# A state-space scan reordered: x turned two steps ahead, state addition and gate one step later, sample states decayed and summed by group over two steps

## What was changed

The loop of each engine is written anew. x is turned by PE two steps ahead instead of one, and `spread` of the next step comes ahead of both results. `take_state` and `gate` of a step move into DVE's next step, and the decay of the prompt's state into POOL's next step. A sample state's decay becomes four instructions of one group each, and its products and additions are placed in three steps: the product of group 0 in the step of `sample_off`, groups 1 to 3 in the next; the decays and additions of groups 0 to 2 in the step after `sample_off`, and of group 3 in the step after that. Samples 1 and 2 start one step later than before. The products of the samples' own weights (`w_blk`) move from DVE's step 0 to POOL's step 1, `sample_own_y` from step 0 to step 2, and `weights(1)` ahead of DVE's loop; in the prologue PE runs `spread(0)` and `sample_rows` first and `b_turn(0)` last, and `mask_cb(0)` follows the samples' rows on DVE. The squares of the last half are summed after the loop. Of the removed lines only those of the first two parts are shown.

```diff
-        OFF_AT = {0: 0, 1: 1, 2: 2, 4: 3, 5: 4, 6: 5, 8: 6, 9: 7}
+        OFF_AT = {0: 0, 2: 1, 3: 2, 4: 3, 5: 4, 6: 5, 8: 6, 9: 7}
+        OWN_Y = 2
...
+        def off_at(t):
+            return OFF_AT.get(t)
+
+        def own_at(t):
+            return OFF_AT.get(t - 1)
+
+        def late_own_at(t):
+            return OFF_AT.get(t - 2)
 
...
+        uses = [("rows",), ("cb", 0), ("x", 0), ("last",), ("xs",), ("x", 1), ("b", 0)]
         for i in range(N_STEPS):
-            c, g = divmod(i, GROUPS)
-            uses += [("own", own_at(i), q) for q in range(GROUPS)] if own_at(i) is not None else []
-            uses += [("x", i + 1)] if i + 1 < N_STEPS else []
-            uses += [("cb", c + 1)] if g == 3 and c + 1 < QT else []
             uses += [("root", q) for q in range(2)] if i == H0_SPREAD else []
+            uses += [("own", own_at(i), q) for q in (1, 2, 3)] if own_at(i) is not None else []
+            uses += [("cb", (i + 3) // GROUPS)] if (i + 3) % GROUPS == 0 and i + 3 < N_STEPS else []
+            uses += [("x", i + 2)] if i + 2 < N_STEPS else []
+            uses += [("own", off_at(i), 0)] if off_at(i) is not None else []
+            uses += [("own_y",)] if i == OWN_Y else []
             uses += [("state", i)]
             uses += [("root", q) for q in range(2, 4)] if i == H0_SPREAD else []
-            uses += [("b", c + 1)] if g == 3 and c + 1 < QT else []
-            uses += [("own_y",)] if i == 0 else []
+            uses += [("b", (i + 1) // GROUPS)] if (i + 1) % GROUPS == 0 and i + 1 < N_STEPS else []
...
+            x_turn(1)
+            b_turn(0)
+            for t in range(N_STEPS):
+                if t + 1 < N_STEPS:
+                    spread(t + 1)
+                if t == H0_SPREAD:
                     root_spread(0)
                     root_spread(1)
+                if own_at(t) is not None:
+                    sample_own(own_at(t), (1,))
+                result(2 * t)
+                result(2 * t + 1)
+                if own_at(t) is not None:
+                    sample_own(own_at(t), (2, 3))
+                if (t + 3) % GROUPS == 0 and t + 3 < N_STEPS:
+                    c_by_b((t + 3) // GROUPS)
+                if off_at(t) is not None:
+                    sample_off(off_at(t))
+                if t + 2 < N_STEPS:
+                    x_turn(t + 2)
+                if off_at(t) is not None:
+                    sample_own(off_at(t), (0,))
+                if t == OWN_Y:
+                    sample_own_y()
+                state_part(t)
+                if t == H0_SPREAD:
                     root_spread(2)
                     root_spread(3)
+                if (t + 1) % GROUPS == 0 and t + 1 < N_STEPS:
+                    b_turn((t + 1) // GROUPS)
+                if t == LAST_OFF + 2:
                     sample_turn()
+                if t == 13:
                     group_squares_on(pe, 0, range(GROUPS))
+            group_squares_on(pe, 1, (0, 1))
...
+            for t in range(N_STEPS + 2):
+                if 1 <= t < N_STEPS:
+                    decays(2 * t)
+                    decays(2 * t + 1)
+                if t == OWN_Y + 1:
                     act.wait_ge(sa_pe, SA_PE["own"])
                     do(act.activation(y_own, ps[:, t_bank["own_y",]], ACT.Copy), sa_act)
+                if t % GROUPS == 0 and 0 < t < N_STEPS:
+                    b_take(t // GROUPS)
+                if t == H0_SPREAD - 1:
                     root_on(act, do, 0)
+                if t >= 2:
+                    square(t - 2)
+                if t - 2 == S_GATED:
                     do(act.activation(SQ[:, :, TOK_S], xc[:, 0:ST, TOK_S], ACT.Square), g_sq)
...
+            for t in range(N_STEPS + 1):
+                if late_own_at(t) is not None:
+                    sample_own(late_own_at(t), 3)
+                if (t + 2) % GROUPS == 0 and t + 2 < N_STEPS:
+                    mask_cb((t + 2) // GROUPS)
+                if t + 1 < N_STEPS:
+                    scaled(t + 1)
+                if own_at(t) is not None:
+                    sample_own(own_at(t), 0)
+                if t >= 1:
+                    gate(t - 1)
+                if t == S_GATED:
                     sample_y()
+                if own_at(t) is not None:
+                    sample_own(own_at(t), 1)
+                if t >= 1:
+                    take_state(t - 1)
+                if t + 1 < N_STEPS:
+                    weights(2 * t + 2)
+                if t == H0_SPREAD:
                     normed(0)
                     normed(1)
+                if t < N_STEPS:
+                    take_y(t)
+                if own_at(t) is not None:
+                    sample_own(own_at(t), 2)
+                if t + 1 < N_STEPS:
+                    weights(2 * t + 3)
+                if t == H0_SPREAD - 1:
                     invert_on(dve, do, 0)
+                if t == H0_SPREAD + 1:
                     normed(2)
                     normed(3)
...
+            def sample_decay(b, g):
+                pool.wait_ge(sa_off, b + 1)
+                decayed(group(st_s[b % STATES], g), e_last[:, QT + b, 8 * g:8 * g + 8], sa_scaled)
+            for t in range(N_STEPS):
+                if late_own_at(t) is not None:
+                    sample_decay(late_own_at(t), 3)
+                if t // GROUPS:
+                    decayed_c(2 * t)
+                    decayed_c(2 * t + 1)
+                if own_at(t) is not None:
+                    sample_decay(own_at(t), 0)
+                    sample_decay(own_at(t), 1)
+                if (t - 1) // GROUPS > 0:
+                    state_decay(t - 1)
+                if own_at(t) is not None:
+                    sample_decay(own_at(t), 2)
+                if t + 1 < N_STEPS:
+                    skip(t + 1)
+                if t == 0:
+                    pool.wait_ge(sa_pe, SA_PE["x"])
+                    x = xc[:, 0:ST, TOK_S]
+                    do(pool.tensor_tensor(x, x, d_skip.rearrange("p (k o) -> p k o", o=1).to_broadcast([P, ST, NS]),
+                                          ALU.mult), sa_pool)
+                if t == 1:
+                    pool.wait_ge(sa_act, SA_ACT["exp"])
+                    for q in range(GROUPS):
+                        r = strip(q)
+                        cb = cbm_s[r].rearrange("p (o n) -> p o n", o=1).to_broadcast([NS, 8, NS])
+                        do(pool.tensor_tensor(w_blk[r, :, r], seg_s[r], cb, ALU.mult), sa_pool if q == 3 else None)
+            state_decay(N_STEPS - 1)
```

More of the change, by code:

```diff
@@ L2563, in build @@
         STATES = 3
-        def own_at(i):
-            return OFF_AT.get(i - 1)
+        def off_at(t):
[4 more added lines that the diff above has]
+            return OFF_AT.get(t - 2)
         top[0] = ssd_base
@@ L2605, in build @@
         SA_PE = {"rows": 1, "last": 2, "x": 3, "spread": 4, "own": 5, "turned": 6}
-        SA_DVE = {"last": 2, "rows": 3, "x": 4, "seg": 5, "weights": 6, "y_rows": 7, "y": 8}
+        SA_DVE = {"last": 2, "rows": 3, "x": 4, "seg": 5, "y_rows": 6, "y": 7}
         SA_ACT = {"last": 1, "c_own": 2, "exp": 3, "y_own": 4}
-        SA_POOL = {"zero": 1, "skip": 2}
+        SA_POOL = {"zero": 1, "skip": 2, "weights": 3}
         s_moved = [sem(f"state{x}_moved") for x in range(STATES)]
@@ L2620, in build @@
         H0_SPREAD = N_STEPS - 1
-        uses = [("b", 0), ("cb", 0), ("rows",), ("x", 0), ("last",), ("xs",)]
+        uses = [("rows",), ("cb", 0), ("x", 0), ("last",), ("xs",), ("x", 1), ("b", 0)]
         for i in range(N_STEPS):
-            c, g = divmod(i, GROUPS)
-            uses += [("own", own_at(i), q) for q in range(GROUPS)] if own_at(i) is not None else []
-            uses += [("x", i + 1)] if i + 1 < N_STEPS else []
-            uses += [("cb", c + 1)] if g == 3 and c + 1 < QT else []
             uses += [("root", q) for q in range(2)] if i == H0_SPREAD else []
+            uses += [("own", own_at(i), q) for q in (1, 2, 3)] if own_at(i) is not None else []
[3 more added lines that the diff above has]
+            uses += [("own_y",)] if i == OWN_Y else []
             uses += [("state", i)]
             uses += [("root", q) for q in range(2, 4)] if i == H0_SPREAD else []
-            uses += [("b", c + 1)] if g == 3 and c + 1 < QT else []
-            uses += [("own_y",)] if i == 0 else []
+            uses += [("b", (i + 1) // GROUPS)] if (i + 1) % GROUPS == 0 and i + 1 < N_STEPS else []
             uses += [("ys",)] if i == LAST_OFF + 2 else []
@@ L2813, in sample_own_y @@
                 claim(pe, bank, sa_act, SA_ACT["y_own"])
-                pe.wait_ge(sa_dve, SA_DVE["weights"])
+                pe.wait_ge(sa_pool, SA_POOL["weights"])
                 for r in range(8):
@@ L2828, in sample_off, with sample_own @@
                 last.then_inc(sa_off, 1)
-            def sample_own(b):
+            def sample_own(b, groups):
                 pe.wait_ge(sa_dve, SA_DVE["x"])
-                for g in range(GROUPS):
+                for g in groups:
```

(56 more changed lines are left out.)

## The computation

```python
def step(h_prev, inp):                       # one chunk of 128 tokens (the prompt), or 4 (a sample)
    xc, dtc, bc, cc = inp
    acum = jnp.cumsum(dtc * a_g, axis=1)
    seg = acum[:, :, None] - acum[:, None, :]
    decay = jnp.exp(jnp.where(causal, seg, -jnp.inf))
    cb = jnp.einsum("blgn,bsgn->blsg", cc, bc)
    xdt = xc * dtc[..., None]
    y = (jnp.einsum("blsgr,bsgrp->blgrp", cb[..., None] * decay, xdt)
         + jnp.einsum("blgn,bgrpn->blgrp", cc, h_prev) * jnp.exp(acum)[..., None])
    to_end = jnp.exp(acum[:, -1:] - acum)
    h_new = (h_prev * jnp.exp(acum[:, -1])[..., None, None]
             + jnp.einsum("bsgn,bsgrp->bgrpn", bc, xdt * to_end[..., None]))
    return h_new, y
...
y = y + xh.astype(jnp.float32) * d_skip.astype(jnp.float32)[:, None]
gated = y.reshape(b, t, SSM_D_INNER) * jax.nn.silu(z.astype(jnp.float32))
gated = rms_norm(...)                        # by group
out = gated.astype(h.dtype) @ w_out
```

## Where the time went without the edit

| what | value |
|---|---|
| median of 3 runs | 2362.39 us |
| the profiled execution's own time | 2351.91 us |
| its span in the trace | 2350.2 us |
| PE busy in the span | 2175.9 us (93%) |
| DVE busy | 1348.5 us (57%) |
| POOL busy | 779.6 us (33%) |
| ACT busy | 516.7 us (22%) |

### Profiler output for the unedited kernel

One profiled execution on the slowest core, in us unless ns is written; L12 is line 12 of the kernel. 1 busy time (PEld: TensorE's weight loads), 2 busy tenths in 40 slices (PEclk: granted clock), 3 DMA queues, 4 the chain that ended last, 5 costly groups with the idle time before them and its releaser, 6 DMA issues.

```text
span 2350.2 us, 33673 instructions
## 1 busy us (share of the span) xinstructions
PE 2175.9 (93%) x11958; PEld 1719.1 (73%) x11958; DVE 1348.5 (57%) x2179; ACT 516.7 (22%) x1195; POOL 779.6 (33%) x665
## 2 busy tenths in 40 slices
PE   8999899998897589999999999998777999999999
PEld 6867777876665367888887787885454778888877
DVE  4457788657893145556631379785766345566412
ACT  2202112106674212011100132323552010111000
POOL 3331000003003733434324246553653334343242
PEclk9999999997899789999999999998878999999999
DMA  4235434204006942522112222220420202112022
GB/s 168 77 104 170 117 111 128 88 13 145 27 1 207 344 175 102 185 79 100 61 74 99 78 72 90 74 90 32 188 110 19 108 36 108 72 72 95 27 99 88
DMA packets 87879, 237.10 MB, mean 101 GB/s; under 512 B 11457, under 2 KB 60738, under 8 KB 73378
## 3 DMA queue, kind: packets, MB, share of 16 engines
q1 hardware_dynamic: 66866, 192.48, 23.0%
q0 software_dynamic: 7024, 29.90, 3.8%
q10 hardware_dynamic: 13824, 12.59, 1.7%
HBM read 218.46 MB, written 23.73 MB: 103 GB/s over the span
## 4 chain that ended last, share of the span: by engine, by line
PE 71%; DVE 16%; issue 5%; POOL 3%; ACT 2%; POOLq 1%; SPq 1%; ACTq 1%; DMA 1%; DVEq 0%
PE ps L342 56%; PE ps L1010 4%; PE ps L1512 2%; PE ps L1525 1%; POOL sbuf L3112 1%; PE ps L1545 1%; DVE sbuf L2501 1%; POOLq L1805 1%; SPq L850 1%; PE ps L923 1%; PE ps L1395 1%; ACTq L850 1%; DVE sbuf L1167 1%; DVE sbuf L1166 1%; DVE sbuf L1158 1%
## 5 line engine op out<-in xcount | busy, mean ns | idle before, releaser
L342 PE MATMUL ps<-sbuf 128*128 128x272 f32 x6048 | 1412.5, 396 | 41.8 <-issue 11.8
L342 PEld LDWEIGHTS ps<-sbuf 128*128 128x128 f32 x6048 | 1154.7, 192 | 298.0 <-issue 21.6
L392 POOL TENSOR_TENSOR sbuf<-sbuf 128x512 f32<-128x512 f32 (+2 forms) x90 | 135.3, 1504 | 730.7 <-PE ps L342 519.2
L361 ACT ACTIVATE sbuf<-ps 128x272 f32<-128x272 f32 x180 | 71.5, 397 | 1113.2 <-PE ps L342 1081.5
L1010 PE MATMUL ps<-sbuf 128*128 128x256 f32 (+1 forms) x1280 | 297.5, 391 | 6.8 <-ACT sbuf L1088 4.6
L1010 PEld LDWEIGHTS ps<-sbuf 128*128 128x128 f32 x1280 | 243.2, 191 | 58.7 <-issue 7.0
L372 DVE TENSOR_TENSOR sbuf<-sbuf,ps 128x272 f32<-128x272 f32 x90 | 39.4, 437 | 249.2 <-PE ps L342 248.2
L401 POOL TENSOR_TENSOR sbuf<-sbuf 128x512 f32<-128x512 f32 (+2 forms) x90 | 141.5, 1572 | 7.8 <-PE ps L342 1.0
L398 POOL TENSOR_TENSOR sbuf<-sbuf 128x512 f32<-128x512 f32 (+2 forms) x90 | 136.1, 1512 | 12.2 <-DVE sbuf L409 5.3
L393 POOL TENSOR_TENSOR sbuf<-sbuf 128x512 f32<-128x512 f32 (+2 forms) x90 | 134.3, 1493 | 7.1
L380 DVE TENSOR_TENSOR sbuf<-sbuf,ps 128x272 f32<-128x272 f32 x90 | 39.4, 438 | 126.4 <-PE ps L342 125.7
(11 more groups left out here) (365 smaller groups left out, 2236.7 us busy)
## 6 DMA issues: line engine op xcount, KB each, us to landing
sbuf<-w_gu SPq DMA_DIRECT2D x44, 1024.0 KB, 5.4
sbuf<-w_down SPq DMA_DIRECT2D x32, 704.0 KB, 5.3
sbuf<-cmp_pages SPq DMA_DIRECT2D x160, 128.0 KB, 2.4
sbuf<-w_ssd_in SPq DMA_DIRECT2D x20, 1024.0 KB, 4.8
sbuf<-cmp_pages ACTq DMA_DIRECT2D x96, 128.0 KB, 3.1
sbuf<-w_nsa_in SPq DMA_DIRECT2D x9, 1024.0 KB, 4.8
sbuf<-sel_k SPq DMA_DIRECT2D x64, 128.0 KB, 2.7
sbuf<-sel_v SPq DMA_DIRECT2D x64, 128.0 KB, 4.2
```

Source lines behind the costliest of these rows:

```text
L342: last = pe.matmul(ps[:, bank_of(u, j), 0:HALF], a[:, kt * P:(kt + 1) * P], b[:, kt], start=kt == 0, stop=kt == kts - 1)
L361: do(act.activation(dst, bank_in(u, j), ACT.Copy), f_copied)
L392: do(pool.tensor_tensor(sv[:, 0], a21, a22, ALU.add), f_sums)
```

## On the chip

New time over old: 0.9855, so faster.

The changed kernel took 2329.18 us, the median of 4 runs (2314.36 to 2338.3); the kernel before, in the same comparison, 2363.63 us. The ratio is 0.9855, with a 95% interval of 0.9825 to 0.9885: 34 us, or 1.45%, less. The profiled execution took 2326.06 us, with a span of 2324.4 us.

What follows compares the result with a forecast made beforehand. The order of work, no full engine, was taken to bind the scan; afterwards POOL's work in sample steps and the spread, ScalarE, weights ring elsewhere. Savings of 9, 11 and 8 us, less 5, gave 23 us: 2339 us, 8 in 10 between 2326 and 2353.

Steps and rivals of the forecast that it cites:

- All three savings: In the scan: 9 us from steps with a sample state, 11 us from the others, 8 us at its start; sum 28 us.
- the sample steps: Six scan steps with a sample state: POOL's own work binds, some 9.5 us with handovers; saves 1.5 us each, 9 us.
- the first steps: Scan's start: the sample's weights leave DVE and the spread no longer stands behind them; saves some 8 us.
- The plain steps: Five scan steps without a sample state: spread, ScalarE and weights bind, some 7.4 us; saves about 2.2 us each, 11 us.
- The deduction of 5 us: In the scan: 5 us taken back, as sample state loads may arrive late and the last gate comes one step later.
- The way in which it could have gone wrong: Eight sample steps: PE waits for late additions in four PSUM banks, DVE for POOL; 12 us steps, about 2370 us; slower 0.05.

## Review

### Why the prediction was right, and which step of it was not

The forecast was 2339 us, between 2326 and 2353; 2329.18 us came. The time came out of the scan, which the forecast had shortened by 28 us with 5 taken back, and which lost 31.5 us. All three savings in its sum came out 1 to 2 us larger than forecast; that they fit so well is in part luck, as the paragraphs on the sample steps and the first steps show.

**Main cause.** Before, PE waited for other engines in nearly every step: 47.0 us of idle time in a scan of 178.8 us; after, 16.1 us of 147.3. In the steps with sample states PE went from 55.8 us busy in 69.5 us to 58.6 in 59.3. The largest waits before were for DVE: 11.5 us until it took y out of its bank, 11.4 us until a sample addition behind POOL's decay had freed the bank for the turn of x, and 7.3 us until the weights were made; of these only 3.6 us, for the weights, are left. No single part removes them. With the turn put back to one step ahead the changed kernel took 2372.70 us, with state addition and gate (and, with them, the product of C and B) put back 2405.40 us, both above the 2361.87 us of the kernel before; with the sample states decayed whole it took 2344.27 us. The turn two steps ahead alone, in the kernel before, made it slower: 2382.85 us.

**The clock more than doubles the price of a wait.** The forecast had no term for it. With the turn one step ahead PE waited 2.2 to 2.4 us in four of the steps with sample states and was idle for 11.9 us from step 4 to step 11; the granted clock of that stretch was 0.81, a mix of its two levels, 1.2 and 2.4 GHz, and PE's own work there took 75.7 us, against 58.6 us at 1.00. Four matmuls a step whose result is not used, put where PE waited, brought the clock to 1.00 and PE's own work to 58.8 us, and made that kernel 13 us faster. The Trainium skill, in TensorE: Matmul & The Clock Gate, section "HAM oscillation — how this bites in real kernels", describes a loop whose waits for transfers bring the array back to its lower clock in each round; the waits here are for DVE and shorter than the section's, and the trace shows the lower clock all the same, with 0.81 and 1.00 for the same loop.

**The sample steps: size right, engine wrong.** The forecast had POOL's own work bind them at 9.5 us, a saving of 9 us. The stretch from step 4 to step 11 lost 10.2 us, and its steps took 6.9 to 9.9 us. But the chain of waits runs on PE, busy 99% of the stretch; POOL is busy 53.8 of 59.3 us, close behind. This is the step that failed: PE's work was left out of the list of what could bind.

**The plain steps: right.** Forecast was a ring of spread, exponentials and weights of 7.4 us and a saving of 11 us. The chain shows just that ring, at 6.9 to 7.3 us, and 12.8 us were saved from step 11 to step 15.

**The first steps: right in sum, by luck.** Forecast were 8 us from moving the samples' own weights off DVE and the spread off from behind their product; 9.0 us came up to step 4. With the samples' own weights alone put back on DVE the kernel took 2337.55 us, and this stretch 39.3 us in place of 35.9: that part is worth 3.4 of the 9.0 us there (5.6 us over the whole scan). Some of the rest is work passed on: samples 1 and 2 start a step later, so PE multiplies two sample states by C up to step 4 in place of three, and has 10 matmul records of the products for their additions in place of 24. The stretch behind took this work on and was shorter even so.

**The deduction of 5 us was not needed.** It stood for sample states loaded too late and for the last gate, one step later. No wait of PE for a loaded sample state is among the longest of the scan. At its end PE's wait for the norm grew from 3.6 to 7.6 us, but the last stretch is only 0.5 us longer.

**The way in which it could have gone wrong was a real one.** The forecast put it in one sentence: four PSUM banks that pass through the sample additions, PE waiting for DVE. The full change escapes it, and parts of it do not: with the turn two steps ahead alone, in the kernel before, PE waited 20.6 us for banks, in five waits of up to 6.2 us. That the parts depend on each other was no step of the forecast, which added them up.

Open: no run parted the clock's share of the 31.5 us from that of the waits, and none put back the state addition without the gate, or either without moving the product of C and B, where 7.3 us of that kernel's waiting stood.

### What to carry to other kernels

When several engines run in lists with few shared buffers, a new order can work only as a whole, as here: an early product holds a bank that a later one needs, so look at the claims, and do not add up what each move would bring. Count PE among what can bind even where its waits make it look loose, with its work taken at the full clock. A wait of PE can cost more than its length, since the work behind it may run at the lower clock: here 17 us of slower work came with 11 us of added waiting.

### What the runs showed of the hardware that was not expected

For the first 21 us of the changed kernel's scan PE had a granted clock of 0.50 and 0.57, its lower level (1.2 GHz) or near it, though by the profile it was busy without a gap, for more than half of that (13.4 of 22.5 us, summed by groups) with matmuls of 32 rows or 32 columns. Just ahead of it, from 1605 to 1611 us, PE had been busy for 3.6 of 6.0 us. No run shows why the clock stayed low so long (busy time by stretch):

```profile
1611.10:1621.00 9.90, 9.89 (x124) 7.31 (x128) 5.74 (x10) 5.48 (x13) 3.54 (x4) 0.50 0.09 34
1621.00:1632.00 11.00, 11.00 (x119) 7.18 (x113) 6.85 (x11) 4.41 (x12) 4.19 (x5) 0.57 0.01 1
1632.00:1647.00 15.00, 14.84 (x118) 8.78 (x116) 13.19 (x20) 8.11 (x23) 11.34 (x12) 1.00 0.32 121
```

And the gate, which reads two operands from SBUF, took between 0.69 and 1.58 us in its 16 instructions (timeline of the changed kernel):

```profile
1665.11 1.45 DVE L3015 TENSOR_TENSOR sbuf<-sbuf 128x512 f32<-128x512 f32 x1
...
1674.54 0.69 DVE L3015 TENSOR_TENSOR sbuf<-sbuf 128x512 f32<-128x512 f32 x1
...
1746.14 0.69 DVE L3015 TENSOR_TENSOR sbuf<-sbuf 128x512 f32<-128x512 f32 x1
```

POOL was at work beside the first two and at rest beside the third; all gates longer than 0.72 us began while POOL was at work. The Trainium skill, in SBUF — State Buffer, section "SBUF: two separate sides", says that such an instruction of DVE and one of GpSimd that reads SBUF keep each other out for a whole instruction; the trace agrees: the 1.45 us are 0.76 more than the gate's 0.69 us, and POOL's instruction beside it had 0.89 us left when the gate began.
